# Last down sweep and final norm in six units with the y products interleaved, on eight cores

## The chip, the cores and the metric

The kernel runs on all 8 cores of one Trainium2 chip. Each core has five engines with an instruction stream of its own: PE (TensorE, matmuls), DVE (VectorE), ACT (ScalarE), POOL (GpSimd) and SP (SyncE, which here only issues DMAs). They are tied together by semaphores. The metric is the device time in microseconds of the slowest of the eight cores. Before the change it is 1147.89 us, the median of 3 runs (1147.24 to 1148.96).

## The reference

One hybrid decoder layer on x of 4 x 4096 x 1024 float32, and a final RMSNorm:

```
h = RMSNorm(x);  P = h @ W_in            # [q | k | v | u | g]
A = DiffAttn(q, k, v);  R = RG-LRU(conv4(u)) * gelu(g)
x = x + concat(A, R) @ W_out
x = x + relu(RMSNorm(x) @ W_up)^2 @ W_down
y = RMSNorm(x) = x * rsqrt(mean(x*x) + eps) * final_g
```

The last two lines are what the change is about. W_up is 1024 x 4096 and W_down is 4096 x 1024.

## The kernel before

Two cores share one sequence of the batch; each owns 2048 of its 4096 tokens, as 16 blocks of 128. Activations are held transposed: the 1024 features as 8 chunks of 128 partitions, the tokens along the free dimension. Attention, the recurrent group and the output projection come first and are ordered by a planner. From the MLP on, each engine has an order written out by hand, and the planner has no part in it.

The MLP goes through the 4096 hidden features in four pairs of groups of 512. For one pair PE makes the up products of both groups for four blocks (`tt`) of 512 tokens; ACT squares and DVE applies the relu mask. Then comes a down sweep: for each of the four blocks of 512 tokens and each of the eight feature chunks `fc`, PE adds up eight matmuls (four with `attn_mixT` and `Vr`, four with `lru_mixT` and `area_w` as sources) in one of the PSUM banks P4 to P7, which it takes in turn (a group, below; L966). DVE adds the bank to the residual x1T (L1448; x1T is a view of the tile `hT`, and the profile writes `hT`). PE may start a group only when the addition of four groups before has freed its bank. POOL casts the weights of the next pair to bfloat16 meanwhile; in the last sweep it has nothing left to do.

In the last sweep (`pair == 3`) the final norm follows the blocks:

- ACT squares x1T two chunks at a time into hmT (`act_sqF`, L1134; hmT appears as `area_l`), each when the two additions are done.
- PE sums the squares over the features with a matmul of ones, eight matmuls for a block (`pe_onesF`, L917). The sums of block tt-1 stand behind all eight groups of block tt, and those of block 3 at the very end.
- ACT makes the inverse root as Ln (L1140) and Exp (L1143) into one of two buffers rt.
- DVE multiplies x1T by the gain and by rt, eight operations for a block (`dve_y`, L1398). They stand in one piece behind the additions of the next block; those of blocks 2 and 3 are at the end.
- SP writes y to memory, two chunks (512 KB) at a time, each when its two products are done (L597). The kernel ends when all 16 writes have landed.

Of the kernel before, what the change touches and what calls it, by code (L numbers as in the profile page):

```python
# [349 lines left out]
def build_program():  # L350
# [31 lines left out]
    with ExitStack() as es:  # L382
# [745 lines left out]
        def act_sqF(e, tt):  # L1128
            if tt == 0:
                e.wait_ge(S["up"], 128)  # L1130
            for q in range(4):
                csl, tsl = slice(2 * q, 2 * q + 2), slice(tt * 512, (tt + 1) * 512)
                e.wait_ge(S["x2add"], 32 * 3 + 8 * tt + 2 * q + 2)
                e.activation(out=hmT[:, csl, tsl], in_=x1T[:, csl, tsl], func=AF.Square).then_inc(S["sqF"], 1)  # L1134

        def act_rtF(e, tt):
            e.wait_ge(S["onesF"], tt + 1)
            if tt >= 2:
                e.wait_ge(S["y"], 8 * (tt - 1))
            e.activation(out=rt[tt % 2][:], in_=P[tt % 4][:], func=AF.Ln, bias=epsc[:, 0:1],  # L1140
                         scale=1.0 / D).then_inc(S["lnF"], 1)
# [437 lines left out]
```

## Time and profile before

| | before |
|---|---|
| median of 3 runs | 1147.89 us |
| the profiled execution | 1147.91 us |
| its span, slowest core (core 1) | 1146.9 us |
| spans of the eight cores | 1141.3 to 1146.9 us |
| PE busy | 1059.8 us, 92% |
| DVE busy | 690.7 us, 60% |
| ACT busy | 592.0 us, 52% |
| POOL busy | 156.5 us, 14% |
| chain that ended last | PE 68%, DVE 16%, issue 6%, DMA 4% |

How to read it: the times come from one profiled execution, the page from its slowest core. "Busy" is a share of the whole span; the last 50 us, which the change touches, are read from the timeline. A row of the timeline gives the start in us, the time from the first start to the last end in us, engine, line, operation, output and input tiles, shapes, how many instructions are merged, and in brackets how long the engine was idle before and what ended that.

### The profile page before, as it was taken

The page shows a single profiled execution, that of the slowest core. Times are in us where ns is not written, and L with a number is a line of the kernel's source. Part 1 is how long each engine was busy: PE and PEld are TensorE (multiplying, and loading weights), DVE is VectorE, ACT ScalarE, POOL GpSimd, SP SyncE. Part 2 cuts the span into 40 slices and gives each one's busy share as a digit, 9 for nine tenths or more (in the row PEclk, how much of TensorE's full clock was granted, in tenths as well). Part 3 has the DMA queues.
Part 4 walks back from the last instruction along what each step waited for, and adds up shares of the span by engine and source line. Part 5 has one row for each costly group of instructions (what it writes and reads, how often), then busy time and mean ns, then how long its engine had stood idle before and what let it go on. Part 6 is the DMA issues. An engine that isn't in the chain of part 4 may idle for free.

```text
span 1146.9 us, 22975 instructions; the slowest of 8 cores (1141.3 to 1146.9 us)
## 1 busy us (share of the span) xinstructions
PE 1059.8 (92%) x7464; PEld 590.2 (51%) x7464; DVE 690.7 (60%) x1375; ACT 592.0 (52%) x766; POOL 156.5 (14%) x216
## 2 busy tenths in 40 slices
PE   4889979999998999989999989999999999999993
PEld 1456556656665656656664534444444444444441
DVE  2777668987888888788534445433344344333465
ACT  3678878778887788877763433201310231023232
POOL 2001050000200000200302015301310221030000
PEclk7989999999999999999999999999999999999998
DMA  8861130000100000100548006502420332040036
GB/s 242 265 176 51 44 103 3 2 23 1 37 2 3 23 2 2 37 3 2 149 124 269 4 28 187 142 12 76 146 74 1 109 111 74 1 120 1 1 98 196
DMA packets 45858, 84.49 MB, mean 74 GB/s; under 512 B 4016, under 2 KB 8496, under 8 KB 45744
## 3 DMA queue, kind: packets, MB, share of 16 engines
q1 hardware_dynamic: 45744, 83.01, 24.8%
q8 instruction: 66, 1.08, 0.4%
q14 instruction: 48, 0.39, 0.1%
HBM read 74.61 MB, written 8.39 MB: 72 GB/s over the span
## 4 chain that ended last, share of the span: by engine, by line
PE 68%; DVE 16%; issue 6%; DMA 4%; ACT 2%; POOL 1%; DVEq 1%; SPq 1%; ACTq 0%; POOLq 0%
PE PS L908 18%; PE P L966 18%; PE PS L715 6%; PE P L735 6%; PE P L853 4%; PE P L785 4%; PE P L798 3%; PE P L759 3%; DVE area_l L1274 3%; DVE area_l L1303 2%; PE P L772 2%; DVE hT L1398 2%; DMA attn_mixT<-wqkv 1%; PE P L818 1%; DVE area_l L1298 1%
## 5 line engine op out<-in xcount | busy, mean ns | idle before, releaser
L1126 ACT ACTIVATE QT<-PS 128x512 f32<-128x512 f32 x128 | 76.1, 597 | 303.2 <-PE PS L908 297.0
L983 ACT ACTIVATE pt<-PS 128x1024 bf16<-128x1024 f32 (+2 forms) x197 | 171.4, 893 | 55.2 <-PE P L735 20.7
L715 PE MATMUL PS<-QT,KT 68*128 68x512 bf16 (+3 forms) x640 | 166.9, 348 | 12.1 <-ACT pt L983 8.2
L1448 DVE TENSOR_TENSOR hT<-P,hT 128x512 f32<-128x512 f32 x128 | 87.9, 691 | 120.3 <-PE P L966 120.3
L966 PE MATMUL P<-attn_mixT,Vr 128*128 128x512 bf16 x512 | 131.4, 379 | 2.1 <-DVE hT L1448 2.1
L966 PE MATMUL P<-lru_mixT,area_w 128*128 128x512 bf16 x512 | 131.4, 379 | 0.0
L983 ACT ACTIVATE attn_mixT<-PS 128x1024 bf16<-128x1024 f32 (+3 forms) x123 | 108.6, 898 | 17.8 <-PE PS L715 9.5
L908 PE MATMUL PS<-area_l,area_w 128*128 128x512 bf16 x512 | 111.2, 379 | 0.0
L735 PE MATMUL P<-Vr,pt 128*128 128x129 bf16 x1336 | 104.4, 220 | 1.8 <-DVE att L1183 1.0
L735 PEld LDWEIGHTS P<-Vr,pt 128*128 128x128 bf16 x1336 | 87.0, 97 | 25.5 <-issue 3.3
L1391 DVE SCALAR_TENSOR_TENSOR lru_mixT<-PS,QT 128x512 bf16<-128x512 f32 x64 | 44.2, 691 | 66.3 <-ACT QT L1126 66.3
L653 POOL TENSOR_TENSOR sm<-sm,mhalf 128x4 f32<-128x4 f32 x16 | 18.8, 1176 | 472.5 <-DVE sm L1200 472.5
L966 PEld LDWEIGHTS P<-attn_mixT,Vr 128*128 128x128 bf16 x512 | 50.0, 98 | 63.0 <-issue 3.1
L1391 DVE SCALAR_TENSOR_TENSOR attn_mixT<-PS,QT 128x512 bf16<-128x512 f32 x64 | 43.8, 690 | 64.0 <-ACT QT L1126 64.0
L966 PEld LDWEIGHTS P<-lru_mixT,area_w 128*128 128x128 bf16 x512 | 50.1, 98 | 60.4
L908 PEld LDWEIGHTS PS<-area_l,area_w 128*128 128x128 bf16 x512 | 50.1, 98 | 60.4
L715 PEld LDWEIGHTS PS<-QT,KT 68*128 68x128 bf16 x640 | 53.4, 98 | 53.3 <-issue 22.4
L1274 DVE SCALAR_TENSOR_TENSOR area_l<-area_l,pv 128x512 f32<-128x512 f32 x96 | 72.9, 759 | 6.8
L759 PE MATMUL P<-hT,wqk_b 128*128 128x512 bf16 x256 | 67.0, 396 | 10.2 <-DVE hT L1219 5.4
L785 PE MATMUL P<-wqk_b,hT 128*128 128x128 bf16 x1024 | 67.0, 224 | 6.6 <-DVE KT L1229 3.6
L785 PEld LDWEIGHTS P<-wqk_b,hT 128*128 128x128 bf16 x1024 | 61.9, 101 | 13.2 <-issue 11.1
L735 PE MATMUL P<-Vr,attn_mixT 128*128 128x129 bf16 x840 | 67.4, 220 | 0.4 <-DVE att L1186 0.4
(120 smaller groups left out, 1549.6 us busy)
## 6 DMA issues: line engine op xcount, KB each, us to landing
wst<-wup SPq DMA_DIRECT2D x64, 256.0 KB, 3.4
wst<-wdn SPq DMA_DIRECT2D x64, 256.0 KB, 3.2
area_l<-xf SPq DMA_DIRECT2D x20, 512.0 KB, 11.9
hT<-xo SPq DMA_DIRECT2D x4, 2048.0 KB, 14.2
yT<-hT SPq DMA_DIRECT2D x16, 512.0 KB, 5.2
wst<-wqkv SPq DMA_DIRECT2D x24, 192.0 KB, 2.6
lru_mixT<-xf SPq DMA_DIRECT2D x8, 512.0 KB, 11.4
wst<-wout SPq DMA_DIRECT2D x16, 256.0 KB, 3.5
```

The costliest lines, as they stand in the source:

```text
L715: i = e.matmul(out[:, col0:512], lhsT=kT, rhs=QT[0:68, n % 2, m, col0:512], start=True, stop=not diag)
L735: i = e.matmul(PO[qi // 2][:, qi % 2, :], lhsT=pt[PLACE[G // 2][0]][:, G % 2, qi * 128:(qi + 1) * 128], rhs=Vr[:, piece % NRING, kb % 8, : ...
L759: i = e.matmul(fill(("k", n, g))[:], lhsT=wqk_b[:, c, 128:256], rhs=hT[:, c, t0:t0 + 512], start=(c == 0), stop=(c == 7))
L785: i = e.matmul(fill(("v", n, g))[:, b * 128:(b + 1) * 128], lhsT=hT[:, c, t0:t0 + 128], rhs=wqk_b[:, c, 256:384], start=(c == 0), stop=(c ...
L853: i = e.matmul(fill(("o", I, fc))[:], lhsT=wo_b[:, kc, fc * 128:(fc + 1) * 128], rhs=mix, start=(kc == 0), stop=(kc == 7))
L908: i = e.matmul(P[ui % 4][:], lhsT=wup_of(s, c)[:, j * 128:(j + 1) * 128], rhs=hmT[:, c, tt * 512:(tt + 1) * 512], start=(c == 0), stop=(c ...
L966: i = e.matmul(P[4 + di % 4][:], lhsT=wdn_g[j // 4][:, j % 4, fc * 128:(fc + 1) * 128], rhs=actT[j // 4][:, j % 4, tt * 512:(tt + 1) * 512 ...
L983: e.activation(out=pt[place][:, :, col0:512], in_=PS[p % 2][:, :, col0:512], func=AF.Exp).then_inc(S["exp"], 1)
L1126: e.activation(out=sqm[ui % 2], in_=P[ui % 4][:], func=AF.Square).then_inc(S["upsq"], 1)
L1274: e.scalar_tensor_tensor(out=uc[cg], in0=b[:, 1 + k:513 + k], scalar=pcol(PC_CW + cg * 4 + k), in1=uc[cg], op0=ALU.mult, op1=ALU.add).then ...
L1391: e.scalar_tensor_tensor(out=actT[s][:, j, tt * 512:(tt + 1) * 512], in0=P[ui % 4][:], scalar=0.0, in1=sqm[ui % 2], op0=ALU.is_gt, op1=ALU ...
L1448: e.tensor_tensor(out=x1T[:, fc, tsl], in0=P[4 + di % 4][:], in1=x1T[:, fc, tsl], op=ALU.add).then_inc(S["x2add"], 1)
```

## The change

The last down sweep is cut into six units of tokens, two of 512 and four of 256, with the same eight groups of eight matmuls in each. The norm goes by units as well. Four things move:

- PE: the sums of unit u-1 stand behind the fourth group of unit u, not behind the eighth, and wait for the squares two chunks at a time.
- DVE: the y products stand one by one behind the additions, chunks 0 to 3 of unit u-1 behind additions 4 to 7 of unit u, chunks 4 and 5 behind additions 0 and 1 of unit u+1.
- POOL takes chunks 6 and 7 of y in each unit: one operation to multiply by the gain once the squares are made, one to multiply by rt.
- SP writes 24 times: 8 writes of 512 KB and 16 of 256 KB, in the order of pairs 0, 3, 1, 2.

The diff, cut to its core:

```diff
+UNITS = [(0, 512), (512, 512), (1024, 256), (1280, 256), (1536, 256), (1792, 256)]
+POOL_Y = 2
...
-            for tt in range(4):
-                tsl = slice(tt * 512, (tt + 1) * 512)
-                for q in range(4):
-                    e.wait_ge(S["y"], 8 * tt + 2 * q + 2)
-                    e.dma_start(out=yT_v[:, 2 * q:2 * q + 2, tsl], in_=x1T[:, 2 * q:2 * q + 2, tsl]).then_inc(S_y, 16)
-            e.wait_ge(S_y, 256)
+            for u, (u0, w) in enumerate(UNITS):
+                usl = slice(u0, u0 + w)
+                for q in (0, 3, 1, 2):
+                    if q < 3:
+                        e.wait_ge(S["y"], (8 - POOL_Y) * u + 2 * q + 2)
+                    else:
+                        e.wait_ge(S["yp"], POOL_Y * (u + 1))
+                    e.dma_start(out=yT_v[:, 2 * q:2 * q + 2, usl], in_=x1T[:, 2 * q:2 * q + 2, usl]).then_inc(S_y, 16)
+            e.wait_ge(S_y, 16 * 4 * len(UNITS))
...
+        def pool_y(e, u):
+            u0, w = UNITS[u]
+            e.wait_ge(S["sqF"], 4 * u + 4)
+            for c in range(8 - POOL_Y, 8):
+                i = e.tensor_scalar(out=x1T[:, c, u0:u0 + w], in0=x1T[:, c, u0:u0 + w], scalar1=pcol(PC_GFIN + c),
+                                    scalar2=1.0, op0=ALU.mult, op1=ALU.mult)
+            i.then_inc(S["yg"], 1)
+            e.wait_ge(S["yg"], u + 1)
+            e.wait_ge(S["rtF"], u + 1)
+            for c in range(8 - POOL_Y, 8):
+                e.tensor_tensor(out=x1T[:, c, u0:u0 + w], in0=x1T[:, c, u0:u0 + w], in1=rt[u % 2][:, 0:w],
+                                op=ALU.mult).then_inc(S["yp"], 1)
...
+        def pe_down(e, di, fc, t0, w):
+            if di >= 4:
+                e.wait_ge(S["x2add"], di - 3)
...
+            for j in range(8):
+                i = e.matmul(P[4 + di % 4][:, 0:w], lhsT=wdn_g[j // 4][:, j % 4, fc * 128:(fc + 1) * 128],
+                             rhs=actT[j // 4][:, j % 4, t0:t0 + w], start=(j == 0), stop=(j == 7))
+            i.then_inc(S["down"], 1)
+
+        def pe_onesF(e, u):
+            u0, w = UNITS[u]
...
             for c in range(8):
+                if c % 2 == 0:
+                    e.wait_ge(S["sqF"], 4 * u + c // 2 + 1)
+                i = e.matmul(P[u % 4][:, 0:w], lhsT=ones_bf[:], rhs=hmT[:, c, u0:u0 + w], start=(c == 0),
+                             stop=(c == 7))
             i.then_inc(S["onesF"], 1)
...
-                for tt in range(4):
-                    e.wait_ge(S["upact"], 16 * (2 * pair + 1) + 4 * tt + 4)
+                for u, (t0, w) in enumerate(UNITS if pair == 3 else [(tt * 512, 512) for tt in range(4)]):
+                    e.wait_ge(S["upact"], 16 * (2 * pair + 1) + 4 * (t0 // 512) + 4)
                     for fc in range(8):
...
+                        pe_down(e, di, fc, t0, w)
                         di += 1
-                    if pair == 3 and tt > 0:
-                        pe_onesF(e, tt - 1)
-            pe_onesF(e, 3)
+                        if pair == 3 and u > 0 and fc == 3:
+                            pe_onesF(e, u - 1)
+            pe_onesF(e, len(UNITS) - 1)
...
+        def act_rtF(e, u):
+            w = UNITS[u][1]
+            e.wait_ge(S["onesF"], u + 1)
+            if u >= 2:
+                e.wait_ge(S["y"], (8 - POOL_Y) * (u - 1))
+                e.wait_ge(S["yp"], POOL_Y * (u - 1))
...
-            for tt in range(4):
-                act_sqF(e, tt)
-                if tt > 0:
-                    act_rtF(e, tt - 1)
-            act_rtF(e, 3)
+            for u in range(len(UNITS)):
+                for q in range(4):
+                    act_sqF(e, u, q)
+                    if u > 0 and q == 1:
+                        act_rtF(e, u - 1)
+            act_rtF(e, len(UNITS) - 1)
...
+                for u, (t0, w) in enumerate(UNITS if pair == 3 else [(tt * 512, 512) for tt in range(4)]):
                     for fc in range(8):
+                        dve_x2add(e, di, pair, fc, t0, w)
                         di += 1
-                    if pair == 3 and tt > 0:
-                        dve_y(e, tt - 1)
-            dve_y(e, 3)
+                        if pair == 3 and u > 0 and fc >= 4:
+                            dve_y(e, u - 1, fc - 4)
+                        elif pair == 3 and u > 1 and fc < 4 - POOL_Y:
+                            dve_y(e, u - 2, fc + 4)
+            for c in range(4, 8 - POOL_Y):
+                dve_y(e, len(UNITS) - 2, c)
+            for c in range(8 - POOL_Y):
+                dve_y(e, len(UNITS) - 1, c)
```

On PE, the end of the program before reads as follows: the last two groups of block 3 (banks P6 and P7), then the sums of blocks 2 and 3 in one run.

```order
L966 MATMUL P6<-attn_mixT,Vr 128x512 x4
L966 MATMUL P6<-lru_mixT,area_w 128x512 x4
L966 MATMUL P7<-attn_mixT,Vr 128x512 x4
L966 MATMUL P7<-lru_mixT,area_w 128x512 x4
L917 MATMUL PS1<-area_l,ones_bf 128x512 x16
```

Now PE ends with the sums of unit 4 between the halves of unit 5, whose last four groups follow, and the sums of unit 5 (`pe_down` is L943 and `pe_onesF` L954 in the changed code).

```order
L943 MATMUL P7<-attn_mixT,Vr 128x256 x4
L943 MATMUL P7<-lru_mixT,area_w 128x256 x4
L954 MATMUL PS0<-area_l,ones_bf 128x256 x8
L943 MATMUL P4<-attn_mixT,Vr 128x256 x4
L943 MATMUL P4<-lru_mixT,area_w 128x256 x4
L943 MATMUL P5<-attn_mixT,Vr 128x256 x4
L943 MATMUL P5<-lru_mixT,area_w 128x256 x4
L943 MATMUL P6<-attn_mixT,Vr 128x256 x4
L943 MATMUL P6<-lru_mixT,area_w 128x256 x4
L943 MATMUL P7<-attn_mixT,Vr 128x256 x4
L943 MATMUL P7<-lru_mixT,area_w 128x256 x4
L954 MATMUL PS0<-area_l,ones_bf 128x256 x8
```

Only eight half-wide sum matmuls are left behind the last group, where sixteen wide ones stood.

On DVE, before, the last additions (L1448) of block 3 and behind them the products (L1398) of blocks 2 and 3, eight and eight:

```order
L1448 TENSOR_TENSOR hT<-P4,hT 128x512
L1448 TENSOR_TENSOR hT<-P5,hT 128x512
L1448 TENSOR_TENSOR hT<-P6,hT 128x512
L1448 TENSOR_TENSOR hT<-P7,hT 128x512
L1398 SCALAR_TENSOR_TENSOR hT<-hT,pv,rt0 128x512 x8
L1398 SCALAR_TENSOR_TENSOR hT<-hT,pv,rt1 128x512 x8
```

Now the same place (additions are L1438, products L1429), where rt0 belongs to unit 4 and rt1 to unit 5:

```order
L1438 TENSOR_TENSOR hT<-P6,hT 128x256
L1438 TENSOR_TENSOR hT<-P7,hT 128x256
L1438 TENSOR_TENSOR hT<-P4,hT 128x256
L1429 SCALAR_TENSOR_TENSOR hT<-hT,pv,rt0 128x256
L1438 TENSOR_TENSOR hT<-P5,hT 128x256
L1429 SCALAR_TENSOR_TENSOR hT<-hT,pv,rt0 128x256
L1438 TENSOR_TENSOR hT<-P6,hT 128x256
L1429 SCALAR_TENSOR_TENSOR hT<-hT,pv,rt0 128x256
L1438 TENSOR_TENSOR hT<-P7,hT 128x256
L1429 SCALAR_TENSOR_TENSOR hT<-hT,pv,rt0 128x256 x3
L1429 SCALAR_TENSOR_TENSOR hT<-hT,pv,rt1 128x256 x6
```

A product now stands between two additions, and behind the last addition there are nine half-wide products in place of sixteen wide ones.

## Rows read from the trace of the kernel before

**Rows 1.** The page: span, chain by engine, POOL's product of four columns.
```profile
span 1146.9 us, 22975 instructions; the slowest of 8 cores (1141.3 to 1146.9 us)
...
PE 68%; DVE 16%; issue 6%; DMA 4%; ACT 2%; POOL 1%; DVEq 1%; SPq 1%; ACTq 0%; POOLq 0%
...
L653 POOL TENSOR_TENSOR sm<-sm,mhalf 128x4 f32<-128x4 f32 x16 | 18.8, 1176 | 472.5 <-DVE sm L1200 472.5
```
**Rows 2.** Span and granted clock of core 7.
```profile
core 7: 1146.6 us, clock 0.986
```
**Rows 3.** Timeline, core 1, PE in the last sweep.
```profile
1100.67 1.03 PE L966 MATMUL P<-lru_mixT,area_w 128*128 128x512 bf16 x4
...
1102.62 1.02 PE L966 MATMUL P<-attn_mixT,Vr 128*128 128x512 bf16 x4 [0.93 <-DVE hT L1448]
...
1119.54 1.02 PE L966 MATMUL P<-attn_mixT,Vr 128*128 128x512 bf16 x4 [1.21 <-DVE hT L1448]
...
1126.44 1.89 PE L917 MATMUL PS<-area_l,ones_bf 128*128 128x512 bf16 x8
...
1128.76 1.89 PE L917 MATMUL PS<-area_l,ones_bf 128*128 128x512 bf16 x8 [0.43 <-ACT area_l L1134]
```
**Rows 4.** Timeline, core 1, DVE.
```profile
1118.71 2.47 DVE L1448 TENSOR_TENSOR hT<-P,hT 128x512 f32<-128x512 f32 x4
...
1126.78 0.69 DVE L1448 TENSOR_TENSOR hT<-P,hT 128x512 f32<-128x512 f32 x1 [1.03 <-PE P L966]
1130.02 10.69 DVE L1398 SCALAR_TENSOR_TENSOR hT<-hT,pv,rt 128x512 f32<-128x512 f32 x16 [2.55 <-ACT rt L1143]
```
**Rows 5.** Timeline, core 1, ACT: last square, Ln and Exp of block 2.
```profile
1127.56 1.06 ACT L1134 ACTIVATE area_l<-hT 128x1024 bf16<-128x1024 f32 x1 [2.04 <-DVE hT L1448]
1128.53 0.67 ACT L1140 ACTIVATE rt<-PS,epsc 128x512 f32<-128x512 f32 x1
1129.29 0.63 ACT L1143 ACTIVATE rt<-rt 128x512 f32<-128x512 f32 x1
```
**Rows 6.** Timeline, core 7, DVE.
```profile
1132.36 10.69 DVE L1398 SCALAR_TENSOR_TENSOR hT<-hT,pv,rt 128x512 f32<-128x512 f32 x16 [2.55 <-ACT rt L1143]
```
**Rows 7.** The 16 writes of y (L597), core 1, then core 7.
```profile
DMA to landing us min/median/max: 4.0/5.2/6.1
...
DMA to landing us min/median/max: 2.7/3.0/3.8
```
**Rows 8.** Half-wide operations: PE timeline; ACT and DVE groups (busy us, mean ns).
```profile
277.97 1.91 PE L818 MATMUL P<-hT,area_w 128*128 128x256 bf16 x16
279.72 1.03 PE L798 MATMUL P<-hT,area_w 128*128 128x512 bf16 x4
...
L983 ACT ACTIVATE pt<-PS 128x512 bf16<-128x512 f32 x21 | 12.6, 599 | 6.9 <-PE PS L719 4.0 <-PE P L735 2.6
L983 ACT ACTIVATE pt<-PS 128x256 bf16<-128x256 f32 x19 | 7.3, 384 | 3.2 <-PE P L735 2.6
...
L1324 DVE SCALAR_TENSOR_TENSOR lru_mixT<-rt,area_l 128x256 bf16<-128x256 f32 x32 | 12.6, 433 | 3.2 <-DVE rt L1318 3.2
```
**Rows 9.** Timeline, DVE without and beside POOL; POOL.
```profile
645.33 4.63 DVE L1342 TENSOR_TENSOR area_l<-hT,rt 128x1024 bf16<-128x1024 f32 x4
...
692.60 5.87 DVE L1342 TENSOR_TENSOR area_l<-hT,rt 128x1024 bf16<-128x1024 f32 x4 [1.85 <-ACT rt L1087]
...
694.70 4.84 POOL L648 CAST Vr<-wst 128x512 bf16<-128x512 f32 x4 [0.40 <-DMA wst<-wdn]
```
**Rows 10.** POOL's multiplications by a column, ns (min/median/max).
```profile
L640 POOL TENSOR_SCALAR wqk_b<-wst,pv x24: 584/715/1336, 156.6 to 471.1; 128x384 bf16<-128x384 f32 x24
...
L645 POOL TENSOR_SCALAR area_w<-wst,pv x32: 691/692/692, 682.5 to 965.1; 128x512 bf16<-128x512 f32 x32
L648 POOL CAST area_w<-wst x32: 613/613/615, 704.5 to 1031.2; 128x512 bf16<-128x512 f32 x32
```
**Rows 11.** Core 1, 1134 to 1136 us: busy us, PEclk, DMA share, GB/s.
```profile
1134.00:1136.00 2.00, 0.00 (x0) 0.00 (x0) 2.00 (x5) 0.00 (x0) 0.00 (x0) 0.92 1.09 250
```

More of the change, by code:

```diff
@@ L67 @@
         "wcast", "wqk0d", "wqk0p", "oproj", "x1add", "sqE", "onesE", "lnE", "rtE", "hm",
-        "up", "upsq", "upact", "down", "x2add", "sqF", "onesF", "lnF", "rtF", "y")
+        "up", "upsq", "upact", "down", "x2add", "sqF", "onesF", "lnF", "rtF", "y", "yg", "yp")
 def geom(I, kb):
@@ L1126, in act_up, with act_sqF @@
                 e.activation(out=sqm[ui % 2], in_=P[ui % 4][:], func=AF.Square).then_inc(S["upsq"], 1)
-        def act_sqF(e, tt):
-            if tt == 0:
+        def act_sqF(e, u, q):
+            if u == 0 and q == 0:
                 e.wait_ge(S["up"], 128)
[L1131 to L1140, printed above, removed]
+            u0, w = UNITS[u]
+            csl, usl = slice(2 * q, 2 * q + 2), slice(u0, u0 + w)
+            e.wait_ge(S["x2add"], 32 * 3 + 8 * u + 2 * q + 2)
+            e.activation(out=hmT[:, csl, usl], in_=x1T[:, csl, usl], func=AF.Square).then_inc(S["sqF"], 1)
+        def act_rtF(e, u):
[4 more added lines that the diff above has]
+                e.wait_ge(S["yp"], POOL_Y * (u - 1))
+            e.activation(out=rt[u % 2][:, 0:w], in_=P[u % 4][:, 0:w], func=AF.Ln, bias=epsc[:, 0:1],
                          scale=1.0 / D).then_inc(S["lnF"], 1)
-            e.wait_ge(S["lnF"], tt + 1)
-            e.activation(out=rt[tt % 2][:], in_=rt[tt % 2][:], func=AF.Exp, scale=-0.5).then_inc(S["rtF"], 1)
+            e.wait_ge(S["lnF"], u + 1)
+            e.activation(out=rt[u % 2][:, 0:w], in_=rt[u % 2][:, 0:w], func=AF.Exp,
+                         scale=-0.5).then_inc(S["rtF"], 1)
         def act_program(e):
@@ L1159, in act_program @@
                     act_up(e, fg, tt)
-            for tt in range(4):
-                act_sqF(e, tt)
-                if tt > 0:
-                    act_rtF(e, tt - 1)
-            act_rtF(e, 3)
+            for u in range(len(UNITS)):
+                for q in range(4):
[3 more added lines that the diff above has]
+            act_rtF(e, len(UNITS) - 1)
         def dve_po(e, n, m, half):
@@ L1392, in dve_up, with dve_y, dve_x2add @@
                                        in1=sqm[ui % 2], op0=ALU.is_gt, op1=ALU.mult).then_inc(S["upact"], 1)
-        def dve_y(e, tt):
-            e.wait_ge(S["rtF"], tt + 1)
-            tsl = slice(tt * 512, (tt + 1) * 512)
-            for c in range(8):
-                e.scalar_tensor_tensor(out=x1T[:, c, tsl], in0=x1T[:, c, tsl], scalar=pcol(PC_GFIN + c),
-                                       in1=rt[tt % 2][:], op0=ALU.mult, op1=ALU.mult).then_inc(S["y"], 1)
+        def dve_y(e, u, c):
+            u0, w = UNITS[u]
+            if c == 0:
+                e.wait_ge(S["rtF"], u + 1)
+            e.scalar_tensor_tensor(out=x1T[:, c, u0:u0 + w], in0=x1T[:, c, u0:u0 + w], scalar=pcol(PC_GFIN + c),
+                                   in1=rt[u % 2][:, 0:w], op0=ALU.mult, op1=ALU.mult).then_inc(S["y"], 1)
+        def dve_x2add(e, di, pair, fc, t0, w):
+            e.wait_ge(S["down"], di + 1)
+            if pair > 0:
+                e.wait_ge(S["x2add"], 32 * (pair - 1) + 8 * (t0 // 512) + fc + 1)
+            else:
+                e.wait_ge(S["x1add"], 8 * (t0 // 512) + fc + 1)
+            e.tensor_tensor(out=x1T[:, fc, t0:t0 + w], in0=P[4 + di % 4][:, 0:w], in1=x1T[:, fc, t0:t0 + w],
+                            op=ALU.add).then_inc(S["x2add"], 1)
         def dve_program(e):
```

31 lines of the change are left out of this document (6 added, 25 removed).

## The prediction

> **What bounds the kernel now.** I read the page first, then the cores, then the timeline of the last 50 us engine by engine. The profiled execution took 1147.91 us, 1.0 us more than its span of 1146.9 us [rows 1], and the median of the runs is 1147.89 us, so the sum can be made on the trace. PE holds 68% of the chain that ended last [rows 1]: until the last down product, work on PE's path sets the time. Then it changes. On core 1 the last down product is followed by the sums of squares of block 2 at 1126.44 [rows 3]; from there 20.5 us pass to the end of the span with hardly any PE work. They are: the wait for the root of block 2, 16 y products on DVE (1130.02 to 1140.71) [rows 4], and 6.2 us until the last write has landed. The y products of block 2 wait for a sum that PE starts only after all of block 3. Earlier in the sweep PE itself waits twice, since eight y products stand on DVE in one piece ahead of the additions that free PE's four banks: the group due at 1100.67 + 0.86 = 1101.53 starts at 1102.62 (1.09 lost), and the second such place shows 1.21 idle where the first showed 0.93, so 1.38 lost [rows 3].
>
> Core 1 has the longest span, but core 7 does the same work 2.34 us later (1132.36 against 1130.02) and still ends at 1146.6 [rows 1, 2, 4, 6], because its writes land in 3.0 us and those of core 1 in 5.2 us at the median [rows 7]. Both must be followed.
>
> **PE: what goes and what comes.** The 2.47 us of waits go if DVE keeps up. DVE then has, per half-wide group, an addition (0.62, a fourth of the 2.47 for four [rows 4], less 0.26 for half the columns = 0.35) and a product (10.69 / 16 = 0.67 [rows 4], half-wide 0.40; the trace's nearest half-wide operation with two inputs takes 0.43 alone [rows 8]): 0.75 us. PE needs for such a group 8 x 0.109 = 0.87 us: 16 matmuls of 256 columns went by in 279.72 - 277.97 = 1.75 us [rows 8], no more per column than wide ones (0.86 for four). So the half-wide groups cost PE nothing extra and DVE has 0.12 us to spare in each. Where 512-wide products meet half-wide groups (unit 2), DVE has 8 x 0.35 + 6 x 0.67 = 6.8 us of work in 8 x 0.87 + 1.73 = 8.7 us. That holds.
>
> New on PE ahead of the last down product are the sums of units 2, 3 and 4, 3 x 0.87 = 2.62 us; those of units 0 and 1 stood there before as well. The last down product thus ends, on core 1, at 1126.44 - 2.47 + 2.62 = 1126.6 us. Nothing is gained or lost up to there.
>
> The new waits inside the sweep: DVE's first product of a unit waits for the root, with additions 5 to 7 queued behind it and PE's banks behind those. The root comes 0.36 + 0.55 + 0.52 = 1.43 us after the sums (steps below), while DVE is through addition 4 only 0.87 + 0.34 + 0.35 = 1.56 after them: no wait. Ln of unit u waits for both engines' y of unit u-2, a whole unit back. The sums wait for each pair of squares, which ACT has done some three groups earlier except in the last unit.
>
> **The tail.** From the end of the last down product: 0.34 to the addition (1126.78 - 1126.44); 0.78 - 0.26 = 0.52 to the square; 1.20 - 0.43 = 0.77 to the matmuls (1128.76 - 1127.56; ACT's forms differ by 599 - 384 = 215 ns for 256 columns [rows 8], and a square is now 512 elements narrower); two last matmuls 0.22, the other six having gone ahead; 0.36 to Ln (1128.53 - 1126.44 - 1.73); 0.76 - 0.21 = 0.55 to Exp; 0.73 - 0.21 = 0.52 to the first product [rows 3 to 5]. Sum 3.28. Six products of 0.40 and 0.08 for the last to come out: 2.48. The last y on DVE is done at 1126.6 + 5.76 = 1132.4, against 1140.71: **8.3 us earlier**. The two products left of unit 4 fit into the 3.28.
>
> **POOL's share.** POOL is idle here before. It now has, per unit, two multiplications by a column (0.69 for 512 columns, 0.58 at least for 384 [rows 10]: 0.11 per 128, hence 0.47 for 256) and two products of two tiles, which the trace does not show. From below they cost what a one-input pass costs, 0.69. From above, two passes, 1.38, or, further off, the 1.18 that a POOL product of four columns takes [rows 1] plus 1.38, some 2.6. I take the fixed 0.25 once and the streaming 0.44 twice: 1.13 for 512, 0.69 for 256, as the nearest row is the one-input pass. POOL's own time is then hidden: 2 x 0.47 before the root, 2 x 0.69 beside DVE's 2.4.
>
> But it is not free for DVE. Four DVE products of two SBUF inputs take 4.63 us alone and 5.87 us beside POOL's casts, whose pace falls from 0.61 to 4.84 / 4 = 1.21 [rows 9, 10]. So each POOL operation that meets one of DVE's products costs DVE its length less about 0.2. The additions have one SBUF input, the other being PSUM. A half-wide POOL product costs 0.5. Two of them fall beside the last six products (1.0), two beside the second half of the last unit (1.0, of which four groups give back 0.12 each), and earlier units leave some 0.3: **1.8 us**. From below this is 0; with products of 1.38 it is about 3. By the Trainium skill, "SBUF — State Buffer", section "Who interferes with whom", whichever of a two-SBUF-input VectorE operation and a GpSimd operation reading SBUF comes second is blocked until the first is through; by that rule, without my 0.2, the four cost 0.8 more and the time is 1141.6. The trace agrees that both sides lose. The skill's "GPSIMD Engine Reference", section "Performance versus the Vector engine", has a two-input GpSimd operation at about 2.6 cycles an element; an estimate from it is 1.3 us for 512 columns, and the time would be near 1141.8.
>
> **Writes and the slowest core.** SP waits for the pairs in the order 0, 3, 1, 2; POOL's pair is ready before DVE's fourth product, so nothing queues behind it. 24 issues take 0.37 each, hidden. The last write is 256 KB, not 512; for core 7 it takes now 1146.6 - 1143.05 = 3.55 us from the last product; I take 3.2 (from 2.9 to 3.55). Core 7: 1143.05 - 8.3 + 1.8 + 3.2 = 1139.8. Core 1: 1132.4 + 1.8 + (3.2 to 6.2) = 1137.4 to 1140.4. With 1.0 around the span the slowest gives **1140.8 us**.
>
> **The rivals.**
> (a) No hold: POOL's work slips between DVE's additions. For it: 8 of 14 DVE operations in a unit don't use a second SBUF input. Against: POOL's products and DVE's start from the same root. 1140.8 - 1.8 = 1139.0.
> (b) The writes set the end. Core 1 moved 250 GB/s while it was saturated [rows 11]. The last two units are 2.1 MB, 8.4 us from about 1127.5: 1136, no bound. But each run is now 1 KB, not 2 KB. If that halves the rate, 16.8 us, 1144.3 and with 1.0 some 1145.3; a part of it gives 1142 to 1145.
> (c) POOL's products are long and DVE becomes the bound of the sweep: the slower side. At 2.6 for 512 and 1.5 for 256 columns, unit 2 holds DVE for 2 x 2.4 + 2 x 0.5 = 5.8 us against 1.9 spare (+3.9); unit 3 for 2 x 1.3 + 2 x 0.3 = 3.2 against 7.8 - 5.7 = 2.1 (+1.1); units 4 and 5 3.2 against 7.8 - 5.2 = 2.6 (+0.6 each); the tail 2.6: 8.8 us, all of the gain (8.3 + 0.35). As holds fall in clumps and PE has only four banks to run ahead, 1 to 2 us come on top: 1150. It decides from about 2.4 us a 512-wide product. Against: it is beyond two full passes.
> (d) The change doesn't do what it says: y products still block the additions (DVE late by three groups, 2.6 us), PE waits again. That is (c) by another door; alone, 2 us more: 1143.
>
> **Chances.** Forecast (hold of 1 to 3 us, 1139.8 to 1142.5) 0.52; (a) 0.18; (b) 0.12; (c) 0.14, of which a little under half on the slower side; (d) 0.04. 0.2% of the time, 2.3 us, is about what can be told from no change. (c) gives 0.05 slower, 0.05 same and 0.04 faster; the rest is faster: 0.90, 0.05, 0.05. The range reaches below to (a) less a microsecond for the other cores, 1138.0, and above to 1145.5, which takes in (b) and the milder part of (c).
>
> **What the next profile would show.** The sweep without PE waits over 0.5 us and its last down product within 1 us of 1126.6 (on core 1's clock); half-wide groups at 0.87; from that end to the last product 6 to 8 us; POOL's products at 0.7 alone and longer beside DVE's, DVE's above 0.48 there. Wrong would be: idle PE before down groups of units 3 to 5 (then the hold is larger), POOL products above 1.5, or more than 5 us from the last issue to landing on all cores (then it is the writes).

## The result, and the profile after

The changed kernel takes 1141.47 us at the median of 6 runs (1140.34 to 1143.57) against 1148.29 for the one before in the same comparison: ratio 0.9944, 95% interval 0.9931 to 0.9956, so 0.56% less time: 6.4 us by the ratio, 6.8 us between the two medians. Forecast were 1140.8 us and a gain. Slow executions, in which the cores of one die ran some per cent longer at a lower granted clock, count in no median and no ratio of this document.

The page of the slowest core, which is now core 2, answers to [rows 1]; the busy lines give us, share of the span and instructions:

```profile
span 1141.6 us, 23338 instructions; the slowest of 8 cores (1134.2 to 1141.6 us)
...
PE 1055.5 (92%) x7503; PEld 605.7 (53%) x7608; DVE 693.2 (61%) x1395; ACT 594.4 (52%) x778; POOL 180.0 (16%) x240
...
PE 68%; DVE 15%; issue 7%; DMA 4%; ACT 2%; POOL 1%; DVEq 1%; SPq 1%; ACTq 0%; POOLq 0%
```

Shares hardly move; a gain of 0.6% doesn't show there. It shows in three lengths, which can be read on every core: the sweep (first down matmul to the end of the last down product), the tail (from there to the last y product of DVE), and the landing (from there to the end of the span). I read them on all eight cores of both profiled executions from the timelines of PE and DVE. The times of a core count from its own first instruction; how far the cores' starts lie apart the traces don't show.

| us | before | after |
|---|---|---|
| sweep | 61.17 | 62.60 |
| tail | 14.27 | 7.11 |
| sweep and tail | 75.44 | 69.71 |
| landing | 3.55 to 6.19 | 2.65 to 3.69 |
| latest start of the sweep, of the eight cores | 1067.61 | 1069.24 |

Sweep and tail agree among the cores to 0.02 us, so a change of 0.1 us can be read there, although the whole time varies by some microseconds. Counted from the start of its sweep, each core is 5.73 us earlier at its last y, and it gains 0.3 to 3.5 more in the landing; the latest core happened to reach the sweep 1.6 us later than in the profile before, which takes a part back.

The tail after, core 2 (timeline: start us, length us, engine, line, operation, tiles, shapes, count, idle before):

```profile
1129.93 1.05 DVE L1429 SCALAR_TENSOR_TENSOR hT<-hT,pv,rt 128x256 f32<-128x256 f32 x1
1129.98 1.60 POOL L668 TENSOR_TENSOR hT<-hT,rt 128x256 f32<-128x256 f32 x2 [2.14 <-ACT rt L1172]
...
1131.84 0.82 PE L954 MATMUL PS<-area_l,ones_bf 128*128 128x256 bf16 x6
...
1132.50 0.41 DVE L1438 TENSOR_TENSOR hT<-P,hT 128x256 f32<-128x256 f32 x1
1132.84 1.26 DVE L1429 SCALAR_TENSOR_TENSOR hT<-hT,pv,rt 128x256 f32<-128x256 f32 x3
1133.01 0.63 ACT L1161 ACTIVATE area_l<-hT 128x512 bf16<-128x512 f32 x1 [0.97 <-DVE hT L1438]
1133.78 0.38 PE L954 MATMUL PS<-area_l,ones_bf 128*128 128x256 bf16 x2 [1.13 <-ACT area_l L1161]
...
1134.37 0.47 ACT L1169 ACTIVATE rt<-PS,epsc 128x256 f32<-128x256 f32 x1 [0.73 <-PE PS L954]
1134.94 0.42 ACT L1172 ACTIVATE rt<-rt 128x256 f32<-128x256 f32 x1
1135.45 3.50 DVE L1429 SCALAR_TENSOR_TENSOR hT<-hT,pv,rt 128x256 f32<-128x256 f32 x6 [1.36 <-ACT rt L1172]
1135.50 1.59 POOL L668 TENSOR_TENSOR hT<-hT,rt 128x256 f32<-128x256 f32 x2 [0.60 <-ACT rt L1172]
```

Where sixteen wide products ran for 10.69 us [rows 4], six narrow ones run for 3.50. Step by step from 1131.84: 0.66 to the last addition (0.34 were worked out), 0.51 to the square (0.52), 0.77 to the two last sum matmuls (0.77), 0.59 to Ln (0.58), 0.57 to Exp (0.55), 0.51 to the first product (0.52), 3.50 for the six (2.48). Two terms are off, the first and the last. At the last POOL multiplies beside DVE; ahead of the first it has done so (1129.98), a DVE product took 1.05 there, and DVE comes late to the additions behind it.

PE no longer loses 1.09 and 1.38 us at two places as in [rows 3]. Its one larger wait in the sweep, core 2, with DVE and POOL ahead of it:

```profile
1105.59 1.86 DVE L1429 SCALAR_TENSOR_TENSOR hT<-hT,pv,rt 128x512 f32<-128x512 f32 x1
1105.63 2.95 POOL L668 TENSOR_TENSOR hT<-hT,rt 128x512 f32<-128x512 f32 x2 [2.70 <-ACT rt L1172]
...
1107.70 1.42 DVE L1429 SCALAR_TENSOR_TENSOR hT<-hT,pv,rt 128x512 f32<-128x512 f32 x1
...
1109.60 0.60 PE L943 MATMUL P<-attn_mixT,Vr 128*128 128x256 bf16 x4 [0.39 <-DVE hT L1438]
...
1116.27 0.60 PE L943 MATMUL P<-lru_mixT,area_w 128*128 128x256 bf16 x4
1116.99 0.60 PE L943 MATMUL P<-attn_mixT,Vr 128*128 128x256 bf16 x4
```

A DVE product that takes 0.74 by itself takes 1.86 and then 1.42 while POOL multiplies. Two POOL products, which take 1.27 each undisturbed (e5 below), cost DVE 1.12 + 0.68 = 1.8 us. Two additions come late, then PE. From start to start, where four matmuls take 0.437, PE loses 0.55 us there, 0.12 one group later, and 0.29 at 1116.99, behind the two POOL products of unit 2 and a DVE product of 1.05: 0.96 in all.

No backlog of writes sets the end. Core 2 from 1136 us, when the fifth unit's writes drain (columns: busy us of PE, PEld, DVE, ACT, POOL, then PEclk, DMA share, GB/s):

```profile
1136.00:1137.00 1.00, 0.00 (x0) 0.00 (x0) 1.00 (x2) 0.00 (x0) 1.00 (x2) 1.00 0.28 89
1137.00:1138.00 1.00, 0.00 (x0) 0.00 (x0) 1.00 (x3) 0.00 (x0) 0.09 (x1) 0.86 0.00 0
...
1139.00:1140.00 1.00, 0.00 (x0) 0.00 (x0) 0.00 (x0) 0.00 (x0) 0.00 (x0) 0.50 1.09 381
```

The same view of the kernel before, core 7:

```profile
1138.00:1140.00 2.00, 0.00 (x0) 0.00 (x0) 2.00 (x4) 0.00 (x0) 0.00 (x0) 0.50 1.06 376
```

The DMA engines stand still from 1137 to 1138 us, the microsecond before the last y is made, and then move 381 GB/s in runs of 1 KB. Core 7 moved 376 in runs of 2 KB before the change, so the shorter runs cost no rate, and the 250 of [rows 11] has another reason. Rival (b) falls with that; what is left in the landing are the last unit's own writes.

### The profile page after: what moved, and what is told of

It is laid out like the page before. It is cut to its first block, busy times and chain, and to the rows that moved or that the text cites. A ratio compares the mean times of both kernels' runs of the same rounds, so it can differ in the third digit from the quotient of the medians.

```text
span 1141.6 us, 23338 instructions; the slowest of 8 cores (1134.2 to 1141.6 us)
## 1 busy us (share of the span) xinstructions
PE 1055.5 (92%) x7503; PEld 605.7 (53%) x7608; DVE 693.2 (61%) x1395; ACT 594.4 (52%) x778; POOL 180.0 (16%) x240
## 4 chain that ended last, share of the span: by engine, by line
PE 68%; DVE 15%; issue 7%; DMA 4%; ACT 2%; POOL 1%; DVEq 1%; SPq 1%; ACTq 0%; POOLq 0%
PE P L943 19%; PE PS L930 18%; PE PS L737 6%; PE P L757 5%; PE P L875 4%; PE P L807 4%; PE P L820 3%; PE P L781 3%; DVE area_l L1305 3%; DVE area_l L1334 2%; PE P L794 2%; DMA attn_mixT<-wqkv 1%; PE P L840 1%; DMA lru_mixT<-xf 1%; DVE area_l L1329 1%
## 5 line engine op out<-in xcount | busy, mean ns | idle before, releaser
L1438 DVE TENSOR_TENSOR hT<-P,hT 128x512 f32<-128x512 f32 (+1 forms) x144 | 90.4, 630 | 116.4 <-PE P L943 116.2
L943 PE MATMUL P<-attn_mixT,Vr 128*128 128x512 bf16 (+1 forms) x567 | 133.0, 355 | 1.0 <-DVE hT L1438 0.4
L943 PE MATMUL P<-lru_mixT,area_w 128*128 128x512 bf16 (+1 forms) x566 | 132.8, 355 | 0.5
L943 PEld LDWEIGHTS P<-attn_mixT,Vr 128*128 128x128 bf16 x576 | 56.1, 98 | 56.0 <-issue 1.2
L943 PEld LDWEIGHTS P<-lru_mixT,area_w 128*128 128x128 bf16 x576 | 56.4, 98 | 54.3
L781 PE MATMUL P<-hT,wqk_b 128*128 128x512 bf16 x238 | 64.2, 402 | 11.8 <-DVE hT L1250 5.0
```

The lines of the kernel that those rows point to most:

```text
L781: i = e.matmul(fill(("k", n, g))[:], lhsT=wqk_b[:, c, 128:256], rhs=hT[:, c, t0:t0 + 512], start=(c == 0), stop=(c == 7))
L943: i = e.matmul(P[4 + di % 4][:, 0:w], lhsT=wdn_g[j // 4][:, j % 4, fc * 128:(fc + 1) * 128], rhs=actT[j // 4][:, j % 4, t0:t0 + w], start= ...
L1438: e.tensor_tensor(out=x1T[:, fc, t0:t0 + w], in0=P[4 + di % 4][:, 0:w], in1=x1T[:, fc, t0:t0 + w], op=ALU.add).then_inc(S["x2add"], 1)
```

## The experiments

The theory: the order and the halving shorten the tail as worked out, and POOL's share costs more than it brings, since each POOL operation that reads SBUF holds up DVE's products of two SBUF inputs. The main rival: POOL relieves DVE, and what is missing from the worked-out gain is due to the half-wide groups or the writes.

### e1_pool_none and e6_pool_none_again: no share for POOL

```diff
-POOL_Y = 2
+POOL_Y = 0
-                for q in (0, 3, 1, 2):
+                for q in range(4):
...
-            for u in range(len(UNITS)):
-                pool_y(e, u)
```

> The changed kernel, but DVE makes all eight y products of a unit and POOL none; the writes go in the order 0, 1, 2, 3. Hold theory (a POOL operation that reads SBUF holds up DVE's products): without POOL each DVE product takes its free pace of 0.40, so the tail from the end of the last down product to the last y is 3.28 + 8 x 0.40 + 0.08 = 6.6 to 6.7 us against 7.11 with POOL, and the sweep shortens from 62.60 to 61.5 to 62.0, since the clumped DVE delays that made PE wait go: 1.0 to 1.6 us faster than the changed kernel on every core, about 1140.2. Rival (POOL's share relieves DVE, the hold is small): two more products of 0.40 come on top of 7.11, tail 7.9, sweep 62.6 or a little more, since DVE then has 6.0 us of work in a half-wide unit of 7.8: 0.8 us slower than the changed kernel, about 1142.3.

Measured: 1139.11 us, ratio to the kernel before 0.9922 (0.9904 to 0.9940). Sweep 61.65, tail 6.50, together 68.15 on all eight cores; landing 2.3 to 2.8. The last products of the slowest core:

```profile
1132.75 0.42 ACT L1167 ACTIVATE rt<-rt 128x256 f32<-128x256 f32 x1
1133.27 3.25 DVE L1424 SCALAR_TENSOR_TENSOR hT<-hT,pv,rt 128x256 f32<-128x256 f32 x8 [0.51 <-ACT rt L1167]
```

Eight products take 3.25 us alone; six took 3.50 beside POOL. The rival expected a tail of 7.9 and falls. The sweep without POOL has no PE wait for DVE and is 0.95 shorter, which is the 0.96 that PE loses above.

The second run of it, in one comparison with the changed kernel and a third version:

> The kernel without POOL's share once more, beside the changed kernel on the same chip. Hold theory: 68.15 from sweep start to last y, 1.56 less than the changed kernel's 69.71, time 1 to 2 us below it. Rival (the first difference of 2.4 us in the medians was between chips): same time as the changed kernel within 0.5 us.

Measured: 1140.07 us, ratio 0.9926 (0.9913 to 0.9939); sweep and tail 68.15 again. The changed kernel there (e7_changed_again):

> The changed kernel once more, for comparison on one chip: 1141 to 1142 us; sweep 62.60, tail 7.11 on every core.

Measured: 1141.06 us, ratio 0.9935 (0.9922 to 0.9948), sweep 62.60, tail 7.11. The difference in time is 1.0 us and the intervals overlap; the difference in sweep and tail is 1.56 us and the same on every core, both times. That removing POOL is faster is shown by those lengths, not by the times.

### e3_no_gain_pass: which of POOL's operations cost

```diff
-            for c in range(8 - POOL_Y, 8):
-                i = e.tensor_scalar(out=x1T[:, c, u0:u0 + w], in0=x1T[:, c, u0:u0 + w], scalar1=pcol(PC_GFIN + c),
-                                    scalar2=1.0, op0=ALU.mult, op1=ALU.mult)
-            i.then_inc(S["yg"], 1)
-            e.wait_ge(S["yg"], u + 1)
```

> The changed kernel without POOL's multiplication by the gain (chunks 6 and 7 of y lack it), so POOL has only its two products in a unit. Hold theory: the gain passes meet DVE's products of chunks 4 and 5 and some of those of wide units, each costing DVE 0.1 to 0.5 us; sweep 62.60 falls by 0.3 to 0.8 us, tail stays at 7.11 within 0.1, since there the gain pass lies in the wait for the root. Rival (only the two-input products hold DVE, or the longer sweep comes from the half-wide groups alone): sweep unchanged at 62.6 within 0.1.

Measured (one run, 1144.47 us): sweep 62.59, tail 7.10. Nothing changes, and DVE's products take 603 ns on the mean (narrow) and 936 (wide), against 606 and 946 in the changed kernel; the gain passes cost the sweep and the tail nothing, against what I expected for the sweep. The whole time is 1.7 us longer than that of the changed kernel's profiled execution (1142.76), as its latest core reached the sweep at 1070.97 and not at 1069.24. The cost lies in the products with the root.

What happens where a gain pass meets DVE's products can be read in the changed kernel, core 2:

```profile
1111.36 0.74 DVE L1429 SCALAR_TENSOR_TENSOR hT<-hT,pv,rt 128x512 f32<-128x512 f32 x1
1111.64 1.81 POOL L662 TENSOR_SCALAR hT<-hT,pv 128x256 f32<-128x256 f32 x2 [3.06 <-ACT area_l L1161]
1112.36 0.74 DVE L1429 SCALAR_TENSOR_TENSOR hT<-hT,pv,rt 128x512 f32<-128x512 f32 x1
```

The gain passes start 0.28 us into a DVE product (0.25 and 0.24 in the next two units). There POOL is the one that loses: two passes take 1.81 us where they take 0.93 in e5, and the DVE products keep their 0.74. POOL's products of units 1 to 5 start within 0.05 us of a DVE product, since the same root releases both, and there DVE loses. So the theory is too wide as put above: reading SBUF is needed for a hold, but a POOL operation that comes when a DVE product is well under way waits itself.

### e4_pool_writes_only: POOL writes but reads nothing

```diff
-                i = e.tensor_scalar(out=x1T[:, c, u0:u0 + w], in0=x1T[:, c, u0:u0 + w], scalar1=pcol(PC_GFIN + c),
-                                    scalar2=1.0, op0=ALU.mult, op1=ALU.mult)
+                i = e.memset(x1T[:, c, u0:u0 + w], 0.5)
...
-                e.tensor_tensor(out=x1T[:, c, u0:u0 + w], in0=x1T[:, c, u0:u0 + w], in1=rt[u % 2][:, 0:w],
-                                op=ALU.mult).then_inc(S["yp"], 1)
+                e.memset(x1T[:, c, u0:u0 + w], 1.0).then_inc(S["yp"], 1)
```

> The changed kernel with POOL's gain passes and products replaced by memsets of the same places (chunks 6 and 7 of y hold a constant), so POOL writes SBUF at the same moments but reads nothing. If it is POOL's reading of SBUF that stops DVE's two-input products: every half-wide DVE product takes 0.47 to 0.48 and every wide one 0.74, the tail is 5.8 us (3.28 + 6 x 0.40 + 0.08), the sweep 61.5 to 62.0. If any SBUF access of POOL does it: the first products beside POOL stay at 0.6 to 1.05, tail 6.5 to 7.1.

Measured (one run, 1138.83 us; two of the eight chunks of y then hold a constant): sweep 61.65, tail 5.76. Groups of DVE and POOL from 1080 us on (busy us, mean ns, idle before):

```profile
L1427 DVE SCALAR_TENSOR_TENSOR hT<-hT,pv,rt 128x256 f32<-128x256 f32 x24 | 10.9, 478 | 1.7 <-ACT rt L1170 1.7
L1427 DVE SCALAR_TENSOR_TENSOR hT<-hT,pv,rt 128x512 f32<-128x512 f32 x12 | 8.9, 744 | 0.1
...
L667 POOL MEMSET hT<- 128x256 f32 x8 | 2.3, 312 | 12.1 <-ACT rt L1170 12.1
```

The same two groups of the changed kernel:

```profile
L1429 DVE SCALAR_TENSOR_TENSOR hT<-hT,pv,rt 128x256 f32<-128x256 f32 x24 | 14.0, 606 | 3.3 <-ACT rt L1172 3.3
...
L1429 DVE SCALAR_TENSOR_TENSOR hT<-hT,pv,rt 128x512 f32<-128x512 f32 x12 | 11.4, 946 | 0.1
```

Writing alone holds up nothing, and the tail is the 5.76 of the prediction's sum without a hold. The whole cost of the hold is thus 69.71 - 67.41 = 2.30 us: 0.95 in the sweep, 1.35 in the tail. The memsets are shorter than the products (0.31 for 0.73), so this alone doesn't separate reading from length; the next one does.

### e5_root_in_psum: POOL reads as before, DVE takes the root from PSUM

```diff
-            e.wait_ge(S["rtF"], u + 1)
+            e.wait_ge(S["rtp"], u + 1)
...
+            if u >= 4:
+                e.wait_ge(S["y"], (8 - POOL_Y) * (u - 3))
...
-            e.activation(out=rt[u % 2][:, 0:w], in_=rt[u % 2][:, 0:w], func=AF.Exp,
+            e.activation(out=P[u % 4][:, 0:w], in_=rt[u % 2][:, 0:w], func=AF.Exp,
                          scale=-0.5).then_inc(S["rtF"], 1)
+            e.activation(out=rt[u % 2][:, 0:w], in_=rt[u % 2][:, 0:w], func=AF.Exp,
+                         scale=-0.5).then_inc(S["rtp"], 1)
...
-                                   in1=rt[u % 2][:, 0:w], op0=ALU.mult, op1=ALU.mult).then_inc(S["y"], 1)
+                                   in1=P[u % 4][:, 0:w], op0=ALU.mult, op1=ALU.mult).then_inc(S["y"], 1)
```

> The changed kernel with POOL's share as it is, but ACT writes the inverse root twice: first into the PSUM bank of the sums, from which DVE's products take it, then into the SBUF tile for POOL. DVE's product now has one SBUF input, POOL still reads SBUF all the time. If two SBUF inputs on DVE are what makes the hold: DVE's products go at their free pace beside POOL (0.47 to 0.48 half-wide), sweep 61.65 and tail 5.76 as with POOL writing only, POOL's products at 0.73 each; 2.3 us earlier on each core than the changed kernel (69.71 from sweep start to last y becomes 67.4), 0.7 earlier than without POOL. If POOL's reading slows any DVE operation on SBUF: tail 6.5 to 7.1, sweep 62.6. If DVE is slower with PSUM as second input: products above 0.50 everywhere, tail above 6.3.

Measured: 1139.55 us, ratio 0.9920 (0.9906 to 0.9934); sweep 61.65, tail 5.71. DVE and POOL from 1080 us on:

```profile
L1433 DVE SCALAR_TENSOR_TENSOR hT<-hT,pv,PS 128x256 f32<-128x256 f32 x24 | 10.8, 473 | 1.6 <-ACT PS L1174 1.6
L1433 DVE SCALAR_TENSOR_TENSOR hT<-hT,pv,PS 128x512 f32<-128x512 f32 x12 | 8.8, 737 | 0.1
...
L668 POOL TENSOR_TENSOR hT<-hT,rt 128x256 f32<-128x256 f32 x8 | 5.7, 728 | 12.0 <-ACT rt L1176 12.0
L668 POOL TENSOR_TENSOR hT<-hT,rt 128x512 f32<-128x512 f32 x4 | 5.0, 1268 | 11.2 <-ACT rt L1176 11.2
```

The first wait is POOL's, the second PE's: the sums of unit 4 may overwrite the bank of unit 0 only when its products are done. POOL does the same products, 0.38 us later (the last four units; 0.59 in unit 1) behind the second Exp, and DVE runs at its free pace. What has changed for DVE is the place of its second input. The shift alone would not free it: on core 0 POOL's two products of the last unit (1133.50, 1.41 us) lie wholly within DVE's six (1133.12, 2.44 us). With e4 this settles the mechanism. It is what the Trainium skill states in "SBUF — State Buffer", section "Who interferes with whom": a VectorE instruction with at most one SBUF input doesn't contend with GpSimd unless it runs in a two-port mode, one with two contends with a GpSimd instruction that reads SBUF. The trace agrees on both sides, 473 against 606 ns.

As to time, it is no gain over leaving POOL out (0.9920 against 0.9926, both in one comparison): the tail is 0.79 shorter, but the landing is 2.9 to 3.8 us against 2.2 to 2.5. The last four writes start within 1.9 us and not 2.4, and on core 0 take 2.1, 2.1, 2.4 and 2.5 us to land, where those of e6 take 2.1 to 2.2. The two longest, 3.7 and 3.8 us, are those of cores 6 and 7; the other six are at 2.9 to 3.0. POOL's two chunks bring nothing measurable here even without the hold.

### e8_order_only and e2_four_wide: what the order brings without the halving

```diff
-UNITS = [(0, 512), (512, 512), (1024, 256), (1280, 256), (1536, 256), (1792, 256)]
+UNITS = [(0, 512), (512, 512), (1024, 512), (1536, 512)]
```

This edit alone is e2; with POOL's share taken away as in e1 it is e8.

> Four units of 512 and no work on POOL, so of the change only the order is left: sums behind the fourth group, products one by one between the additions. Sum of rows: sweep 61.17 - 2.47 + 1.73 = 60.43; tail 4.6 for the wide chain and 8 x 0.668 + 0.08 = 10.0; 70.4 from sweep start to last y, against 75.44 before and 68.15 with six units: the order would be worth 5.0 us and halving 2.3. Rival (halving is what brings it, the order alone leaves eight products and the root in the tail as before, with DVE late): tail above 11, 72 or more.

Measured (one run, 1144.68 us): sweep 60.43, tail 9.97, together 70.40 on all cores, to the tenth what the rows gave. The end of core 0, with the root in time and eight wide products behind it:

```profile
1131.01 3.39 DVE L1424 SCALAR_TENSOR_TENSOR hT<-hT,pv,rt 128x512 f32<-128x512 f32 x5
1134.64 5.39 DVE L1424 SCALAR_TENSOR_TENSOR hT<-hT,pv,rt 128x512 f32<-128x512 f32 x8 [0.24 <-ACT rt L1167]
```

> The changed kernel with four units of 512 tokens, so interleaving and POOL's share without the halving. If the order of the work brings most of the gain: sweep 61.17 - 2.47 + 1.73 for the sums of unit 2 = 60.4, up to 61 with holds; tail 4.6 for the wide chain (0.34 + 0.78 + 1.20 + 0.43 + 0.36 + 0.76 + 0.73), six products of 0.67 and 2 holds of about 1.0 = 10.7 us; so 14.27 becomes 10.7 and the last y comes 4.0 to 4.4 us earlier than before the change on every core, time 1143.5 to 1144.5. If halving brings most of it: less than 3 us earlier, 1145.5 or more. If halving only costs (more instructions, narrower writes) and gives nothing: as fast as the changed kernel, 1141.5.

Measured: 1144.93 us, ratio 0.9973 (0.9964 to 0.9983). Sweep 60.43, tail 10.81; landing 4.0 to 7.7. POOL's share costs 0.84 us here, all of it in the tail: the wide groups leave DVE room enough for the holds in the sweep. Sweep and tail are 4.20 us shorter than before the change, as expected, but the time gains only 3.1 by the ratio and stays above the expected 1143.5 to 1144.5: the landing has not become shorter (4.0 to 7.7 against 3.55 to 6.19). The slowest core, 5, makes its last y at 1136.18, 3.06 before core 7 on its own clock, and yet has the longest span. Its writes of 512 KB and those of core 4 take 5.8 and 5.7 us at the median, like the 5.2 of core 1 in [rows 7]; core 7's take 3.2. Cores 4 and 5 reach the sweep at 1064.80 and 1064.94, and in e5 it is again two such cores, 6 and 7 (1064.84 and 1064.97), that land last. That cores side by side slow each other's writes is likely but not shown.

### e9_in_one_piece: halved units, but the products in one piece

```diff
-                        if pair == 3 and u > 0 and fc >= 4:
-                            dve_y(e, u - 1, fc - 4)
-                        elif pair == 3 and u > 1 and fc < 4 - POOL_Y:
-                            dve_y(e, u - 2, fc + 4)
+                    if pair == 3 and u > 0:
+                        for c in range(8):
+                            dve_y(e, u - 1, c)
```

> Six units and no work on POOL, but DVE's eight products of a unit stand in one piece behind the additions of the next unit, as before the change; the sums stay behind the fourth group. If it is the pieces that made PE wait: a piece of eight wide products (5.3 us) stands before the additions of a half-wide unit, where PE runs out of its four banks after 4 x 0.87 = 3.5 us, and a piece of eight narrow ones takes 3.2; sweep 64 to 66 instead of 61.65, tail 7.2 (0.34 + 0.35 + the piece of unit 4, 3.2, + 8 x 0.40 + 0.08): 72 to 73 from sweep start to last y, worse than four wide units in the new order (70.4). Rival (the place of the products doesn't matter once the sums stand early): sweep below 62.2, tail 7.2.

Measured (one run, 1145.95 us): tail 7.10; sweep 65.48 on cores 0, 1 and 4, and 67.15 on the other five. Without the clock loss told below that is 72.58 together, 4.43 more than e1 and 2.18 more than e8. The pieces matter: halving with DVE's products in one piece is worth less than the new order unhalved, although the sums stand early here too. The 1.67 us that five cores lose on top come from the clock. PE of core 2, then the same core in stretches of 2 us, where the third column from the end is the granted clock:

```profile
1114.15 0.60 PE L939 MATMUL P<-attn_mixT,Vr 128*128 128x256 bf16 x4 [2.01 <-DVE hT L1433]
...
1116.38 1.06 PE L939 MATMUL P<-attn_mixT,Vr 128*128 128x256 bf16 x4
```

```profile
1112.00:1114.00 2.00, 0.14 (x2) 0.00 (x0) 2.00 (x5) 0.00 (x0) 0.00 (x0) 1.00 1.02 397
1114.00:1116.00 2.00, 1.85 (x15) 1.55 (x16) 1.43 (x5) 1.53 (x3) 0.00 (x0) 0.85 1.01 391
1116.00:1118.00 2.00, 2.00 (x11) 1.40 (x10) 0.42 (x1) 0.88 (x3) 0.00 (x0) 0.50 0.02 5
1118.00:1120.00 2.00, 2.00 (x17) 1.61 (x16) 0.78 (x3) 0.26 (x1) 0.00 (x0) 0.80 0.01 4
```

PE stood still for 2.01 us, and from about 1115.5 to 1119 its granted clock is 0.50 (1.2 GHz, not 2.4): four matmuls take 1.06, not 0.60. That is 3.4 us at half the clock, and half of it is 1.7. Core 0 waits as long, and its clock stays at 1.00.

### e10_narrow_end: further down

```diff
-UNITS = [(0, 512), (512, 512), (1024, 256), (1280, 256), (1536, 256), (1792, 256)]
+UNITS = [(0, 512), (512, 512), (1024, 256), (1280, 256), (1536, 256), (1792, 128), (1920, 128)]
```

(without POOL's share, as e1)

> No work on POOL, and the last unit of 256 tokens is cut in two of 128, seven units in all. For narrowing further: each step of the last chain and each product loses its columns again, tail 3.28 - 0.5 + 8 x 0.27 + 0.08 = 5.0 instead of 6.50, sweep longer by the sums of one more unit, 0.44: 67.1 from sweep start to last y, 1 us earlier than 68.15. Against it: DVE needs 8 x (0.22 + 0.40) = 5.0 us in unit 5 and 3.9 in unit 6, PE only 4.4 and 3.9, and the chain from the last addition over square, sums, Ln, Exp to the first product (2.8 us) no longer fits beside four groups of 0.44: DVE waits for the root with additions behind it and PE for banks. By that the sweep is 63 to 64.5, tail 6 to 6.5, 70 to 71 in all, slower by 2 to 3 us.

Measured (one run, 1140.65 us): sweep 63.25, tail 6.29, together 69.54; landing 1.9 to 2.1. Narrower is no longer better: 1.39 us more than e1, less than the 2 to 3 expected. In the last two units DVE waits for the root and PE for DVE (core 5):

```profile
1126.28 0.48 DVE L1424 SCALAR_TENSOR_TENSOR hT<-hT,pv,rt 128x256 f32<-128x256 f32 x1 [0.88 <-ACT rt L1167]
...
1127.11 0.38 PE L939 MATMUL P<-attn_mixT,Vr 128*128 128x128 bf16 x4 [0.40 <-DVE hT L1433]
```

### The parts together

From the start of the sweep to the last y of DVE, on every core:

| version | sweep | tail | sum | step |
|---|---|---|---|---|
| before | 61.17 | 14.27 | 75.44 | |
| order only (e8) | 60.43 | 9.97 | 70.40 | -5.04 |
| and halved (e1) | 61.65 | 6.50 | 68.15 | -2.25 |
| and POOL's share: the changed kernel | 62.60 | 7.11 | 69.71 | +1.56 |
| POOL's share with the root in PSUM (e5) | 61.65 | 5.71 | 67.36 | |

Of the 7.29 us from before to e1 two thirds are the order and one third the halving, and POOL's share gives back a fifth. The order is two moves, the early sums and the products between the additions; e9 prices the second alone, with halved units (4.43), and no run prices the first. In the table the landing is left out: halved writes also land 0.5 to 2 us earlier. The versions to keep are e1 or e5, 0.7 to 0.8% faster than the kernel before.

## Why the prediction was right, and where its terms were off

- **What bounds the kernel.** Right. Both PE waits of [rows 3] went, and DVE keeps up where POOL doesn't stop it.
- **The end of the last down product.** Forecast 0.15 us later than before, plus about 0.8 of hold; measured 1.43 later. On core 1's clock that is 1127.87, outside the "within 1 us of 1126.6" that the prediction wanted to see. The hold there is 0.95. The other 0.33 is a step that I called free: "the half-wide groups cost PE nothing extra". The sweep without any hold is 61.65, not 61.32. Such a group takes 0.874 us against 0.863 for half a wide one [rows 3, 8]; I had this row and rounded it away, and there are 32 groups.
- **The tail.** The chain of 3.28 and the six products of 0.40 add up to the hundredth: 5.76 in e4. Single steps are off by up to 0.02.
- **POOL's products.** I took 1.13 and 0.69 us; they take 1.27 and 0.73 (e5). Taking the fixed part once and the streaming twice was nearly right; the prediction's estimate of 1.3 for the wide one, from the 2.6 cycles an element in the Trainium skill's "GPSIMD Engine Reference", section "Performance versus the Vector engine", is nearer. The trace agrees with the slope: 1268 - 728 = 540 ns for 256 columns are 2.5 cycles an element at the 1.2 GHz of that section.
- **The hold.** Forecast 1.8 us, measured 2.30 (against e4). A narrow POOL product costs DVE 0.53 in the tail (3.50 against 2.44 for six in e5, with two of POOL's beside them), so "its length less 0.2" holds. What was too small is the part ahead of the last products, given as 0.5 (last unit) and 0.3 (earlier units); it is 0.95 in the sweep and 0.32 of delay of the last addition. The term that was mis-sized is the 0.3 for the earlier units: PE loses 0.96 there, 0.67 of it behind POOL's two wide products of unit 1. The prediction had found 8.7 us of room for 6.8 us of DVE work at that place and wrote "That holds"; but the hold of 1.8 falls on two neighbouring products and isn't given back before PE has run out of its four banks. The 0.5 for the last unit was too much, it is the 0.32.
- **The gain passes.** I had counted none of the 1.8 on them in the tail, and e3 shows that they cost nothing anywhere. Before e3 I expected 0.3 to 0.8 in the sweep; that was wrong.
- **What POOL's share is worth.** The prediction priced its cost but never set it against DVE doing the work, 2 x 0.40 us. By its own numbers the share (1.8) was dearer than the products it saves (0.8); the step from 68.15 to 69.71 says the same.
- **Landing and slowest core.** Forecast 3.2 us, measured 2.65 on the slowest core. The forecast end of the slowest core, 1139.8, was missed by 1.8 us: 0.8 from the terms above (5.73 instead of 6.5 earlier), -0.5 from the landing, and 1.6 because the latest core began its sweep at 1069.24 and not at 1067.61. In the profiled executions here the latest start lies between 1067.6 and 1071.0 with nothing changed ahead of the sweep, and the profile before has one of the earliest. The rows can't forecast that; the median of six runs, 1141.47, lies 0.7 from the forecast. That it lies so near is luck in part: a tail and sweep 0.8 too long and a landing 0.5 too short nearly cancel.
- **The rivals.** (a) would be e4 or e5: possible, but not this kernel. (b) fell: DMA at rest at 1137 us. (c) was real in kind, DVE is held and PE waits, but at 1.27 a wide product it costs 2.3 and not 9 us. (d) is seen in e9 and not in the changed kernel, whose only larger idle stretch of PE is 0.39.

## What to carry to other kernels

Read the tail of a kernel as a chain of its own: from the last matmul of the long phase each product that could have been made earlier counts in full, and moving the sums and the products by half a unit was worth 5.0 us where halving added 2.3. Before work goes to an idle POOL, see whether its reads of SBUF meet DVE operations with two SBUF inputs; eight DVE products alone (3.25 us) were faster than six beside POOL (3.50), and if POOL has to help, put one of DVE's inputs in PSUM; here that took away the hold of 2.3 us and still was no faster than POOL left out. Compare short stretches core by core: sweep and tail repeat to 0.02 us, where the time of the slowest core varies by 3.
